# Third input block, positions and later blocks loaded only after the key and value weights

### Which function is being tuned?

```python
h = rms_norm(x, norm_w[layer])
proj = jnp.einsum('btd,de->bte', h, w_in[layer])
(a_q, a_k, a_v, a_gate, b_q, b_k, b_v, b_gate, b_low,
 m_a, m_b) = jnp.split(proj, offsets, axis=-1)
q = rope(a_q.reshape(bsz, t, A_HEADS, A_HEAD_DIM), positions)
k = rope(a_k.reshape(bsz, t, A_KV_HEADS, A_HEAD_DIM), positions)
o_a = sliding_window_attention(q, k, v, a_sinks[layer]) * jax.nn.silu(a_gate)
y_a = jnp.einsum('bte,ed->btd', o_a, w_a_proj[layer])
...
o_b = gated_linear_attention(...)
y_b = jnp.einsum('bte,ed->btd', o_b, w_b_proj[layer])
merged = jax.nn.sigmoid(m_a) * y_a + jax.nn.sigmoid(m_b) * y_b
x = x + jnp.einsum('btd,de->bte', merged, w_out[layer])
return rms_norm(x, final_norm_w)
```

### What does the change do?

One wait is put into SyncE's program: the load of input block 3, and everything behind it in that program, is issued only when the key and value weights have landed.

```diff
             x_load(1)
             e.dma_start(out=cst_sb[:], in_=cst).then_inc(s["dconst"], 16)
             x_load(2)
+            e.wait_ge(s["dkv"], 16)
             x_load(3)
             e.dma_start(out=pos_in[1].bitcast(I32), in_=pos[1]).then_inc(s["dpos1"], 16)
             x_load(4)
```

### What does the profiler show before the change?

The page is one execution under the profiler, slowest core; times in us unless marked ns, Lnnn a source line. Parts: engine busy times, 40 slices in busy tenths (PEclk is TensorE's granted clock), DMA queues, the critical chain, the costliest instruction groups (busy, mean ns, idle before and its releaser), DMA issues.

```text
span 721.2 us, 16480 instructions; the slowest of 8 cores (716.4 to 721.2 us)
## 1 busy us (share of the span) xinstructions
PE 690.1 (96%) x6336; PEld 550.0 (76%) x6336; DVE 424.1 (59%) x686; ACT 277.3 (38%) x420; POOL 190.2 (26%) x194
## 2 busy tenths in 40 slices
PE   5688999999999999999999999999999999999995
PEld 2467888888888888868878768588586785886972
DVE  6578676667686665736543564354743646453645
ACT  3236534344444432345242533414533236233231
POOL 4112222222222221301241504314215042151321
PEclk9999999999999999999999999999999999999998
DMA  8999524269423241499991112131130120301222
GB/s 172 201 191 183 180 82 147 82 150 206 119 55 105 62 134 53 145 167 195 188 205 38 46 59 74 45 115 37 45 114 16 60 75 15 132 16 41 93 95 95
DMA packets 32366, 76.32 MB, mean 106 GB/s; under 512 B 4285, under 2 KB 6845, under 8 KB 32290
## 3 DMA queue, kind: packets, MB, share of 16 engines
q1 hardware_dynamic: 21278, 53.58, 23.8%
q0 software_dynamic: 11008, 21.69, 19.3%
q10 hardware_dynamic: 4, 0.01, 0.0%
HBM read 71.13 MB, written 17.56 MB: 123 GB/s over the span
## 4 chain that ended last, share of the span: by engine, by line
PE 90%; DMA 3%; DVE 3%; issue 2%; ACT 1%; POOL 0%; DVEq 0%; POOLq 0%; ACTq 0%
PE bigB L268 27%; PE bigA L268 26%; PE bigB L290 7%; PE bigA L290 7%; PE bigA L280 4%; PE bigB L280 3%; PE ps L331 2%; DMA wkv<-w_kv 2%; PE pk L343 2%; PE tp L354 1%; PE tp L298 1%; PE tp L507 1%; PE ps L484 1%; PE pk L498 1%; PE ps L486 1%
## 5 line engine op out<-in xcount | busy, mean ns | idle before, releaser
L268 PE MATMUL bigA<-hR,ws 128*128 128x256 bf16 x1312 | 150.0, 273 | 0.0
L268 PE MATMUL bigB<-hR,ws 128*128 128x256 bf16 x1248 | 142.6, 273 | 0.0
L268 PEld LDWEIGHTS bigA<-hR,ws 128*128 128x128 bf16 x1312 | 127.0, 98 | 15.9 <-issue 0.8
L268 PEld LDWEIGHTS bigB<-hR,ws 128*128 128x128 bf16 x1248 | 121.0, 98 | 15.5 <-issue 0.6
L1191 ACT ACTIVATE ra<-ps 128x1024 bf16<-128x1024 f32 x60 | 61.3, 1022 | 77.5 <-PE ps L331 77.5
L1436 POOL TENSOR_TENSOR ra<-r 128x256 bf16<-128x256 f32 x56 | 43.2, 801 | 139.3 <-DMA r<-r 139.3
L268 PE MATMUL bigB<-GR,ws 128*128 128x256 bf16 x544 | 62.2, 273 | 0.8 <-DVE lows L837 0.8
L268 PEld LDWEIGHTS bigB<-GR,ws 128*128 128x128 bf16 x544 | 52.8, 98 | 7.6 <-issue 1.3
L268 PE MATMUL bigA<-GR,ws 128*128 128x256 bf16 x480 | 54.8, 273 | 0.3 <-DVE GR L814 0.3
L268 PEld LDWEIGHTS bigA<-GR,ws 128*128 128x128 bf16 x480 | 46.7, 98 | 6.1 <-issue 0.6
L787 DVE TENSOR_TENSOR ra<-ra,maskF 128x1024 bf16<-128x1024 bf16 x60 | 43.9, 732 | 7.5 <-ACT ra L1191 7.4
(11 more groups left out here) (200 smaller groups left out, 1104.8 us busy)
## 6 DMA issues: line engine op xcount, KB each, us to landing
ws<-w_units POOLq DMA_DIRECT2D x16, 1024.0 KB, 21.6
x<-x SPq DMA_DIRECT2D x25, 512.0 KB, 3.7
r<-r SPq DMA_DIRECT2D x56, 128.0 KB, 2.3
out<-x SPq DMA_DIRECT2D x14, 512.0 KB, 2.7
yscr<-ys SPq DMA_DIRECT2D x16, 256.0 KB, 2.6
hscr<-hR SPq DMA_DIRECT2D x8, 512.0 KB, 5.3
hR<-hscr SPq DMA_DIRECT2D x8, 512.0 KB, 3.9
ys<-yscr SPq DMA_DIRECT2D x16, 256.0 KB, 2.9
```

What stands on the lines that cost most here:

```text
L268: m = e.matmul(p[:, c * 256:(c + 1) * 256], lhsT=w[:, k, c * 128:(c + 1) * 128], rhs=src[:, k, :], start=(k == 0), stop=(k == 7))
```

### How long did it take before?

| what | before |
|---|---|
| median of 3 runs | 722.97 us |
| profiled execution, time | 723.05 us |
| its span on the slowest core | 721.2 us (cores 716.4 to 721.2) |
| TensorE busy | 690.1 us, 96% of the span |
| VectorE, ScalarE, GpSimd busy | 59%, 38%, 26% |
| chain that ended last | TensorE 90%, DMA 3%, VectorE 3%, issue 2% |
| of it, DMA wkv<-w_kv | 2% |
| DMA share of the first two 18 us slices | 8 and 9 tenths |

### What was expected?

The prediction took the start to be bound by the transfer of the key and value weights, with TensorE almost gapless behind it. 4 us won less about 3 given back made 721.9 us, range 719.5 to 724.5.

### What happened to the run time?

The kernel needs nearly the same time, 0.15% less.

The kernel with the change takes 721.68 us (median of 20 runs) against 723.04 us for the kernel before (20 runs): a ratio of 0.9985, 95% interval 0.9978 to 0.9992, or 1.4 us faster. Times are medians of all runs, while ratios and intervals use only the runs in which no die of the chip fell to a lower clock, a slower state that some executions are in. The profiled execution took 721.66 us, its slowest core 719.8 us (cores 717.1 to 719.8).

What follows compares the result with a forecast made beforehand.

Steps and rivals of the forecast that it cites:

- 3.5 to 4 us won at the key and value weights: Between 9 and 27 us, taking out the other queue's 24.2% lands these weights 3.5 to 4 us earlier, near 22.4 us.
- Block 3 lands at 31 us or later and holds the first exp: Block 3, issued about 22.5 us, lands at 31 or later; its square delays the first exp to 34.5 to 35: no gain.
- Query unit 1 lands just before TensorE needs it, and both queues must move the same bytes by then, so `Q(1)` ends only 1 us sooner: Put-off bytes share the engines with query unit 1, so `Q(1)` ends perhaps 1 us earlier than 37.9, not 4.
- the sum: Over the kernel's start: 4 us won at the weights, about 3 given back.
- A microsecond won at the start would be kept: Behind the start TensorE works almost without a gap to the end, so a microsecond won at the start stays won.

### Why was the prediction right, and the step that failed?

The main cause: with the blocks and positions out of the way, the key and value weights land about 3.7 us sooner (their transfer took 12.72 us instead of 16.45 on the slowest core), and on the mean of the eight cores `KV(0)`, the first product that needs them, starts 3.3 us sooner (21.0 us against 24.3) and the first scores 4.0 us sooner (27.3 against 31.3). Two things give most of that back. TensorE then waits for block 3, which now comes late: at the second rotary swap, a product of TensorE, the cores are only 1.8 us ahead (35.4 against 37.2). And on six of eight cores that swap runs partly or wholly at TensorE's lower clock: the gate product `GA(0)` behind it begins 0.8 us sooner on the mean (43.7 against 44.6) and 1.15 us sooner on the last core (45.72 against 46.87). Behind it every core needs 674 to 676 us with and without the change, so the time moved by about that much: 1.4 us, 721.68 against 723.04.

- **3.5 to 4 us won at the key and value weights: held.** It was worked out as 24.2% of an 18 us stretch, the other queue's share of the transfer engines' time. 3.7 us were measured, in the transfer on the slowest core and in the landing on the mean of the cores (20.5 us against 24.2). The slowest core's weights landed 4.8 us sooner, but 1.05 us of that is an earlier issue (8.69 against 9.74), ahead of the wait that was put in. The Trainium skill, "DMA: Bandwidth & Descriptors", section "Queues, rings and completion order", says that each transfer engine takes turns between the queues that have work for it; shares of 79.2% and 24.2% side by side before, and 100.9% and 2.8% after, fit with that, while the taking of turns itself is in no run here.
- **Block 3 lands at 31 us or later and holds the first exp: held.** On the slowest core its square began at 30.55 us, the exp at 34.05 (34.5 to 35 forecast), and TensorE, done with `Q(1)`, waited 2.1 us until block 3 was scaled. With the wait put on the later query weights, block 3 was squared 8.1 us later and `GA(0)` began 8.1 us later. With 1 MB of other weights moved out of the way of a later wait (below), block 3 issued early gave a ratio to the kernel before of 0.9952, and block 3 late 0.9977: its lateness costs 1.8 us, net of the key and value weights, whose first product starts 1.1 us later when block 3 goes ahead of them (22.0 against 20.9).
- **Query unit 1 lands just before TensorE needs it, and both queues must move the same bytes by then, so `Q(1)` ends only 1 us sooner: this step failed.** Its first half was right: on the slowest core before, the second half of these weights was issued at 11.91 and landed 22.6 us later, at 34.5 us, just behind the start of `Q(1)` at 34.23. What failed is that the bytes put off had to be moved by then. After the change the same load, issued at 11.39, took 18.9 us and landed at 30.3, and `Q(1)` ended at 32.3 us against 37.9, 5.6 us sooner. Up to those two landings the weights' queue had moved the same 3.0 MB, the queue of blocks and positions 0.66 MB instead of 1.88 (rows below). The positions, block 4 and block 5 landed at 32.8 to 39.5 us, and nothing read them before 41.7.
- **TensorE's clock, which the sum left out, worked both ways.** Before, the slowest core waited 3.36 us for the key and value weights and then ran `KV(0)` at a granted clock of 0.53, in 1.84 and 1.91 us; after the change the slowest core did not wait there and took 1.04 and 1.06 us at 1.00 (rows below). Five of eight cores lost time in this way before, among them the four with the longest spans, and none after. So on the slowest core the first scores began 6.05 us sooner (27.95 against 34.00) and not 4. At the second rotary swap the clock took it back: the swap took 3.1 to 3.75 us on six of eight cores, where all eight had taken 1.95. Two cores of the changed kernel, which both start that swap at 36.54 us, show the price below: one kept the upper clock level (2.4 GHz), the other spent most of the window at the lower one (1.2 GHz) and started `GA(0)` 1.85 us later (45.72 against 43.87). When 16 spare products filled TensorE's wait, the swap took 1.95 us on seven of eight cores, and 3.39 on the eighth with no wait over 0.63 us ahead of it.
- **"A microsecond won at the start would be kept": true of this change, not in general.** With block 3 issued early, `GA(0)` began 2.3 us sooner than before, and the kernel was 2 us slower (ratio 1.0027). The transfers of the fourth rotary swap (the swaps behind the second are transfers) then stood 13.5 us in a queue that was full up to about 80 us, TensorE waited 4.5 us for them and ran at a lowered clock behind the wait. With 1 MB of weights issued behind that swap the same start gave 0.9952; the late weights alone, on the kernel before, gave 1.0009. The early start alone and with the late weights ran on two chips, each against the kernel before on its own. The changed kernel starts late enough to miss most of this: on the two slowest cores of its profile TensorE did not wait there at all, on the others at most 1.3 us.

Query unit 1 on the slowest core before and after: issue and landing of its second half, and the two queues from 9 us to that landing (9 to 34.5 us before, 9 to 30.3 us after):

```profile
11.91 0.72 POOL L1417 DMA_DIRECT2D ws<-w_units  x1
ws<-w_units POOLq DMA_DIRECT2D x1, 512.0 KB, 22.6
q0 software_dynamic: 1570, 3.05, 81.6%
q1 hardware_dynamic: 591, 1.88, 22.7%
...
11.39 0.72 POOL L1417 DMA_DIRECT2D ws<-w_units  x1
ws<-w_units POOLq DMA_DIRECT2D x1, 512.0 KB, 18.9
q0 software_dynamic: 1554, 3.02, 94.9%
q1 hardware_dynamic: 212, 0.66, 9.1%
```

`KV(0)` in the timelines of the same two cores, with the window that holds it (us, busy time of PE, PEld, DVE, ACT, POOL, granted clock, transfer share, GB/s):

```profile
26.33 1.84 PE L315 MATMUL bigB<-hR,wkv 128*128 128x256 bf16 x8 [3.36 <-DMA wkv<-w_kv]
27.96 1.91 PE L318 MATMUL bigB<-wkv,hR 128*128 128x128 bf16 x16
26.30:29.90 3.60, 3.57 (x27) 3.12 (x28) 0.00 (x0) 0.00 (x0) 0.00 (x0) 0.53 1.03 236
...
21.92 1.04 PE L315 MATMUL bigB<-hR,wkv 128*128 128x256 bf16 x8
22.80 1.06 PE L318 MATMUL bigB<-wkv,hR 128*128 128x128 bf16 x16
21.90:23.90 2.00, 2.00 (x30) 1.90 (x29) 1.70 (x3) 0.00 (x0) 0.00 (x0) 1.00 1.05 158
```

The windows from 34 to 42 us of core 1 (first) and core 6 of the changed kernel (columns as above):

```profile
34.00:42.00 8.00, 6.13 (x52) 4.01 (x53) 6.89 (x15) 4.20 (x7) 1.46 (x3) 1.00 1.02 244
...
34.00:42.00 8.00, 6.99 (x36) 3.49 (x37) 5.53 (x11) 3.35 (x6) 1.46 (x3) 0.57 1.06 231
```

The second rotary swap in the timelines of the same two cores, in the same order:

```profile
36.54 1.95 PE L526 MATMUL bigB<-r,F 128*128 128x512 f32 x4 [0.63 <-DVE r L762]
...
36.54 3.75 PE L526 MATMUL bigB<-r,F 128*128 128x512 f32 x4 [0.32 <-DVE r L762]
```

On both, TensorE had idled from 32.2 or 32.3 to 34.4 us, until block 3 had come and been scaled. The Trainium skill, "TensorE: Matmul & The Clock Gate", Part 1, has the array at these two levels, the lower one when it has been idle; the trace agrees in 3.75 against 1.95 us, and core 1 shows that the same idle time does not always bring the fall.

So the forecast of 721.9 us came out on its sum, 4 us won and about 3 given back, and in part by luck. Of the two places named for the give-back, block 3 was right and query unit 1 was not. On the slowest cores of the two profiles the lead was 4.4 us at `KV(0)`, 6.05 at the first scores, 5.6 at the end of `Q(1)`, 3.3 when block 3 was transposed, 3.0 at the second swap and 1.15 at `GA(0)`: the clock's gain of 1.6 us and its loss of 1.85 us, neither of them in the sum, nearly cancel.

What stays open: on the chip of the runs with block 3 early, alone, later, and with spare products, a core that started `GA(0)` at 44.0 us waited 3.7 us at the fourth swap; in the changed kernel's own profile two cores with the same start did not wait. How much the change keeps on that chip was not measured. What decides which core loses its clock behind the same wait is open too.

### What carries over to other kernels?

Holding back a transfer moves its bytes and takes none away: find the next reader of each load held back, in its engine's program order, before counting the win. Here block 3 came back as a loss, while the positions and blocks 4 and 5 had until 41.7 us. That a consumer ran without a wait says nothing of when its data came; the landing has to be read from the transfer itself. An engine that no longer waits may also keep its clock, and the next wait may lose it. While the transfer engines are full, a start made earlier runs into the next small transfer that queues behind the same backlog; moving a large load that is needed late (1 MB here; 3.5 us faster than before together with the early start, nothing alone) opens that place.

### What did the runs show of the hardware?

- A wait for data can cost more than its length. Behind the 4.5 us wait at the fourth swap the granted clock read 0.80 and 0.82 in the next windows, a product took 6.07 us in place of 3.60, and the core lost 8 us behind `GA(0)` in all.
- The same program on two cores of one chip, with the same 2.1 to 2.2 us of idling before the products that lead to the swap, kept its clock on one core and lost it on another. In the profile of the kernel before, the cores' spans (716.4 to 721.2 us) differ almost wholly by what comes ahead of `GA(0)`: behind it they need 673.8 to 674.9.
- In the changed kernel a load of 512 KB took 4.7 us for block 0 at the start, and 8.9 us for block 3 beside the weights' queue; four transfers of 128 KB took 5 to 6 us, or 13.5 where they were issued at 69 to 71 us into engines that were full up to about 80.
